# Decoder layer on 8 cores: in the first quarter of branch B's gates the u tiles run ahead of the zb tiles

**Profile.** The page is one execution under the profiler, slowest core; times in us unless marked ns, Lnnn a source line. Parts: engine busy times, 40 slices in busy tenths (PEclk is TensorE's granted clock), DMA queues, the critical chain, the costliest instruction groups (busy, mean ns, idle before and its releaser), DMA issues.

```text
span 715.0 us, 11468 instructions; the slowest of 8 cores (710.2 to 715.0 us)
## 1 busy us (share of the span) xinstructions
PE 647.3 (91%) x3226; PEld 287.1 (40%) x3226; DVE 403.5 (56%) x642; ACT 397.3 (56%) x684; POOL 261.8 (37%) x266
## 2 busy tenths in 40 slices
PE   2798978989989988999999999879999999999993
PEld 0243333434434544444444343324444444444441
DVE  4856667713344588888888888702222222224776
ACT  0456765764542388887778888883222222223664
POOL 3654235614540123211111111003445443453886
PEclk9999999999999999999999999999999999999997
DMA  8973033301211100010000000000644343411634
GB/s 245 301 253 95 23 95 115 119 0 60 89 60 60 31 2 2 2 60 1 2 2 1 1 1 1 1 1 1 206 177 165 116 138 121 169 59 31 236 148 177
DMA packets 26637, 60.15 MB, mean 84 GB/s; under 512 B 3152, under 2 KB 14928, under 8 KB 26448
## 3 DMA queue, kind: packets, MB, share of 16 engines
q1 hardware_dynamic: 26144, 58.96, 25.3%
q10 hardware_dynamic: 432, 0.45, 0.3%
HBM read 48.85 MB, written 8.39 MB: 80 GB/s over the span
## 4 chain that ended last, share of the span: by engine, by line
PE 77%; ACT 6%; issue 6%; DMA 5%; DVE 5%; POOL 1%; DVEq 0%; SPq 0%; ACTq 0%; POOLq 0%
PE ps L666 29%; PE ps L901 9%; PE ps L952 8%; PE ps L866 7%; PE ps L914 6%; PE ps L808 4%; PE ps L940 4%; PE ps L936 4%; DMA wst<-xTc 4%; ACT tmp L1092 3%; PE ps L681 2%; DMA wst<-w_v 1%; PE ps L904 1%; ACT tmp L1098 1%; PE ps L869 1%
## 5 line engine op out<-in xcount | busy, mean ns | idle before, releaser
L666 PE MATMUL ps<-xTb,wbf 128*128 128x512 bf16 x896 | 206.4, 383 | 7.8 <-ACT tmp L1070 3.4
L1092 ACT ACTIVATE tmp<-ps 128x512 bf16<-128x512 f32 (+1 forms) x320 | 159.2, 531 | 40.3 <-PE ps L901 17.8
L666 PEld LDWEIGHTS ps<-xTb,wbf 128*128 128x128 bf16 x896 | 86.3, 98 | 111.0 <-issue 11.6
L901 PE MATMUL ps<-qT,kT 97*128 97x512 bf16 (+1 forms) x320 | 109.0, 345 | 18.6 <-ACT tmp L1092 14.5
L1302 DVE TENSOR_REDUCE mx<-ps 128x2 f32<-128x1024 f32 x96 | 113.5, 1215 | 5.0 <-PE ps L866 3.0
L914 PE MATMUL ps<-tmp,Vp 128*128 128x512 bf16 (+1 forms) x320 | 102.7, 346 | 0.2
L1326 DVE SCALAR_TENSOR_TENSOR Vp<-Vp,ps 128x512 f32<-128x512 f32 x32 | 22.0, 688 | 126.6 <-PE ps L940 126.6
L866 PE MATMUL ps<-kT,qT 96*128 96x512 bf16 (+2 forms) x320 | 88.9, 347 | 2.2 <-DVE mx L1302 2.0
L616 POOL TENSOR_TENSOR tmp<-tmp,ZA 128x512 f32<-128x512 f32 x16 | 20.2, 1265 | 190.2 <-ACT tmp L1101 187.3
L1306 DVE TENSOR_REDUCE mx<-ps 128x1 f32<-128x128 f32 (+3 forms) x128 | 56.6, 484 | 34.1 <-PE ps L869 33.5
L628 POOL TENSOR_TENSOR kT<-Vp 128x512 bf16<-128x512 f32 x32 | 40.5, 1267 | 87.1 <-DVE Vp L1328 87.1
(11 more groups left out here) (149 smaller groups left out, 849.4 us busy)
## 6 DMA issues: line engine op xcount, KB each, us to landing
wst<-w_g SPq DMA_DIRECT2D x36, 512.0 KB, 3.8
out<-xTb SPq DMA_DIRECT2D x15, 512.0 KB, 2.8
wst<-w_o SPq DMA_DIRECT2D x8, 512.0 KB, 5.1
qT<-x SPq DMA_DIRECT2D x8, 512.0 KB, 4.9
wst<-xTc SPq DMA_DIRECT2D x7, 512.0 KB, 8.6
qT<-xTc SPq DMA_DIRECT2D x6, 512.0 KB, 10.2
wst<-w_v SPq DMA_DIRECT2D x4, 512.0 KB, 5.8
qT<-nmT SPq DMA_DIRECT2D x128, 0.2 KB
```

Source lines behind the costliest of these rows:

```text
L666: i = e.matmul(dst, lhsT=lhsT[:, dk, :], rhs=xTb[:, dk, ts(tc)], start=dk == 0, stop=dk == 7)
L901: i = e.matmul(ps[:, slot % 2, c0:512], lhsT=kT[0:97, h, j * 128:(j + 1) * 128], rhs=qT[0:97, h, c * 512 + c0:(c + 1) * 512], start=True, ...
L1092: e.activation(out=PT[slot % NP][:, c0:512], in_=ps[:, slot % 2, c0:512], func=AF.Exp, scale=QSCALE).then_inc(a_exp, 1)
```

**Timings so far.**

| what | value |
|---|---|
| median of 3 runs | 718.57 us (716.12 to 718.64) |
| the profiled execution | 716.52 us |
| span of its slowest core (core 0) | 715.0 us (the 8 cores: 710.2 to 715.0) |
| TensorE busy in the span | 647.3 us (91%) |
| ScalarE busy | 397.3 us (56%) |
| VectorE busy | 403.5 us (56%) |
| GpSimd busy | 261.8 us (37%) |
| TensorE's share of the chain that ended last | 77% |

**Computes.**

```python
h = jnp.einsum('bsd,dn->bsn', x, w_in[l]) + b_in[l]
c_q, c_kv, k_pe, z_a, u, v, z_b, g_a, g_b = split_columns(h)
y_a = mla_attention(c_q, c_kv, k_pe, ...) * jax.nn.silu(z_a)
y_b = spatial_gating(u, v, ...) * jax.nn.silu(z_b)
...
def spatial_gating(u, v, ln_g, ln_b, w_s, b_s):
    u = jax.nn.gelu(u)
    v = layer_norm(jax.nn.gelu(v), ln_g, ln_b)
    ...
    mixed = jnp.einsum('gts,bcsgd->bctgd', jnp.tril(w_s), vc) + b_s.T[:, :, None]
    return u * mixed.reshape(bsz, seq, SGU_WIDTH)
```

**Modification.** The first quarter's u tiles are made first, and then its zb tiles; ScalarE's list follows. For the first four tiles of each kind the banks are exchanged (u in 0 to 2, zb in 3 to 5), with a wait each where the second quarter goes back to the old banks. The weight groups 0 and 1 are loaded in exchanged order, since the ring is filled in that order, and `group_done` follows. ScalarE's list has two table loads fewer in the gates: the silu load ahead of zb 0 (among the normalisations) and the gelu load behind zb 3 go, since gelu is still loaded from v; and zb 0 to 3 and zb 4 to 7 stand under one silu load.

```diff
--- before.py
+++ after.py
@@ -339,7 +339,7 @@
         g_in = [0] * 36
 
         def group(i):
-            g_in[i] = piece(w_g[i], 1024, ring(i), 128)
+            g_in[i] = piece(w_g[1 - i if i < 2 else i], 1024, ring(i), 128)
 
         for i in range(12 + NRING):
             group(i)
@@ -385,9 +385,19 @@
 
         QBANK, VBANK = (0, 1, 2, 3, 7, 6), (2, 3, 7, 6)
 
+        def zb_bank(n):
+
+            return n % 3 + (3 if n < 4 else 0)
+
+        def u_bank(n):
+
+            return n % 3 + (0 if n < 4 else 3)
+
         def group_done(w, i):
 
-            if i < 8:
+            if i < 2:
+                w.wait_ge(p_zb if i else p_u, 4)
+            elif i < 8:
                 w.wait_ge(p_u if i % 2 else p_zb, 4 * (i // 2) + 4)
             elif i < 12:
                 w.wait_ge(p_za, 4 * (i - 8) + 4)
@@ -835,21 +845,25 @@
                 w.wait_ge(g_cast, g_in[2 * p])
                 w.wait_ge(g_cast, g_in[2 * p + 1])
 
-                for what, tc in (("zb", 0), ("zb", 1), ("zb", 2), ("u", 0), ("u", 1), ("u", 2), ("zb", 3), ("u", 3)) if p == 0 else (
+                for what, tc in (("u", 0), ("u", 1), ("u", 2), ("u", 3), ("zb", 0), ("zb", 1), ("zb", 2), ("zb", 3)) if p == 0 else (
                         ("zb", 0), ("zb", 1), ("zb", 2), ("zb", 3), ("u", 0), ("u", 1), ("u", 2), ("u", 3)):
                     n = 4 * p + tc
                     if what == "zb":
                         if p:
                             mixed(p - 1, tc)
+                        if n < 3:
+                            w.wait_ge(a_v, V_DONE[3 + n])
+                        if 4 <= n < 7:
+                            w.wait_ge(a_u, 4)
+                        w.wait_ge(a_zb, n - 2)
+                        project(ring(2 * p if p else 1), tc, ps[:, zb_bank(n), :]).then_inc(p_zb, 1)
+                    else:
                         if n == 2:
                             w.wait_ge(a_v, V_DONE[2])
-                        w.wait_ge(a_zb, n - 2)
-                        project(ring(2 * p), tc, ps[:, n % 3, :]).then_inc(p_zb, 1)
-                    else:
-                        if n < 3:
-                            w.wait_ge(a_v, V_DONE[3 + n])
+                        if 4 <= n < 7:
+                            w.wait_ge(a_zb, 4)
                         w.wait_ge(a_u, n - 2)
-                        project(ring(2 * p + 1), tc, ps[:, 3 + n % 3, :]).then_inc(p_u, 1)
+                        project(ring(2 * p + 1 if p else 0), tc, ps[:, u_bank(n), :]).then_inc(p_u, 1)
             for tc in range(NT):
                 mixed(3, tc)
 
@@ -1039,8 +1053,17 @@
                 p, tc = divmod(n, NT)
                 w.wait_ge(p_zb, n + 1)
                 w.wait_ge(g_uz, n - 3)
-                e.activation(out=zb[tc], in_=ps[:, n % 3, :], func=AF.Silu, bias=bm[:, 12 + p:13 + p],
+                e.activation(out=zb[tc], in_=ps[:, zb_bank(n), :], func=AF.Silu, bias=bm[:, 12 + p:13 + p],
                              scale=1.0).then_inc(a_zb, 1)
+
+            def u_out(n):
+                p, tc = divmod(n, NT)
+                w.wait_ge(p_u, n + 1)
+                w.wait_ge(g_rot, 8)
+                w.wait_ge(a_nv, (0, 0, 14, 15)[n] if n < 4 else 16)
+                w.wait_ge(v_yb, n - 3)
+                e.activation(out=ub[n % 4], in_=ps[:, u_bank(n), :], func=AF.Gelu_apprx_tanh, bias=bm[:, 8 + p:9 + p],
+                             scale=1.0).then_inc(a_u, 1)
 
             for s_ in range(19):
                 if s_ < 16:
@@ -1054,22 +1077,19 @@
                     w.wait_ge(v_nv, t + 1)
                     e.activation(out=vn[:, t, :], in_=vt[t % 4], func=AF.Identity, bias=nmr, scale=rs).then_inc(a_nv, 1)
                 if s_ >= 16:
-                    zb_out(s_ - 16)
-
-            for p in range(4):
-                for tc in range(NT):
-                    if 4 * p + tc >= 3:
-                        zb_out(4 * p + tc)
+                    u_out(s_ - 16)
+            u_out(3)
+            table(AF.Silu)
+            for n in range(8):
+                zb_out(n)
+            for p in range(1, 4):
                 table(AF.Gelu_apprx_tanh)
                 for tc in range(NT):
-                    n = 4 * p + tc
-                    w.wait_ge(p_u, n + 1)
-                    w.wait_ge(g_rot, 8)
-                    w.wait_ge(a_nv, 16)
-                    w.wait_ge(v_yb, n - 3)
-                    e.activation(out=ub[n % 4], in_=ps[:, 3 + n % 3, :], func=AF.Gelu_apprx_tanh, bias=bm[:, 8 + p:9 + p],
-                                 scale=1.0).then_inc(a_u, 1)
+                    u_out(4 * p + tc)
                 table(AF.Silu)
+                for tc in range(NT):
+                    if p < 3:
+                        zb_out(4 * p + 4 + tc)
             for p in range(4):
                 for tc in range(NT):
                     n = 4 * p + tc
```

**Forecast.** ScalarE's order, with zb 3 ahead of u 0, was taken to stall TensorE; 3.54 us of stall plus 1.59 us of clock gave 5.1 us, so 713.5 us from the median 718.57; range 711.0 us to 715.5 plus 1.0 us.

**Effect.** The edit saved 0.67% of the run time.

The kernel with the change takes 711.85 us as the median of 10 runs (709.92 to 714.7); the kernel before took 717.46 us as the median of its 10 (with the three shown above). The ratio is 0.9933, with a 95% interval of 0.9911 to 0.9954. Of 717.46 us that is 4.8 us less, and by the interval 3.3 to 6.4 us. The profiled execution took 714.70 us, the longest of the ten; its spans go from 706.6 to 713.1 us by core, and core 5 is the slowest.

A forecast was written before the change was run, and what follows sets the result against it.

The forecast's parts named there:

- What bounds the kernel: Branch B's first gate quarter: TensorE idles 3.39 us before u 3, as ScalarE's list has zb 3 ahead of u 0.
- The stall, 3.54 us, and no new wait: First quarter of branch B's gates: 3.54 us go, and zb 3 keeps 1.9 us to spare.
- Rival B: The wait moves to zb 3 if gelu is loaded again between normalisations; 2 us lost, 715.5 us; chance 0.07.
- The clock in the quarter, 1.59 us on core 0, 0 to 2.71 by core: Slow tiles behind the stall in branch B's first quarter were expected to go, gaining 1.59 us on core 0.
- Rival A: Only the first quarter's idle time comes back, slower tiles come anyhow; 3.5 us gained, 715.0 us; chance 0.08.
- Branch A's gate, "likeliest 0": At the gates' end, the 3.23 us wait moves ahead; its slow tiles may change by 1.0 us either way, likeliest 0.
- The profiled execution, 711.4 us: Whole kernel: the profiled execution of 716.52 us would become 711.4 us with the 5.1 us gain.
- GpSimd, the weight groups, the exchange of banks at nothing: First quarter: GpSimd's products and casts come earlier, and exchanging weight groups moves equal bytes at equal places; nothing gained or lost.
- Rival C: The clock falls in the denser gates; 8 slow tiles would lose 13.4 us, giving 726.9 us; chance 0.04.
- Rival D: Something later is tied to a fixed time and the gain is waited out there; 718.6 us; chance 0.04.

The follow-up runs named there:

- e1: The kernel before with only zb 3 moved behind u 3 on TensorE and ScalarE; ratio to before 0.9936.
- e2: The kernel before with its stall ahead of u 3 filled by 14 matmuls whose result is not used; ratio to before 1.0004.
- e0: The change timed again with no edit; 713.04 us against 717.84 us for the kernel before, ratio 0.9930.
- e7: The change with the banks, weight order and waits of the kernel before, so only the order differs; ratio to before 0.9933.
- f3: The change with two further table loads between u 3 and zb 0 on ScalarE, timed once more; ratio to before 0.9938.

**Why the prediction was right, and where a term was off.**

The time is inside the range, and the forecast, 5.1 us or 0.7% less than the median, meets the measured 4.8 us (3.3 to 6.4).

*What bounds the kernel.* Right: ScalarE's order put u 0 behind zb 3. e1 moved that alone and got all of it.

*The stall, 3.54 us, and no new wait.* Right. The quarter was to take 20.4 us and takes 20.44; the spare time ahead of zb 3 was to be 1.9 us and is 1.85. Rival B is out: no table load came between the u tiles.

*The clock in the quarter, 1.59 us on core 0, 0 to 2.71 by core.* Right in place and size: the clock reads 1.00 there, and e2 shows that the slow tiles come from the idle time, as filling it removes them. Rival A is out as a mechanism.

*Branch A's gate, "likeliest 0".* **This step failed.** In the change and its three relatives (e0, e1, e7) this part took 0.6 to 0.8 us more than before in the mean of the cores. That is inside the 1.0 us that the prediction allowed, but it is a cost and not 0. All four are held against one execution of the kernel before; by core, 31 of their 32 took 81.84 us or more, where 6 of 8 before took 81.34 us or less. So of the 4.9 us that the quarter gained in the mean, the profiles keep 3.3 to 3.7 us to the end, and the mean spans of the timed runs 4.1 to 4.4 us. e2 removes just the clock's part, 1.3 us, and keeps 0.1 ± 0.2 us of it. What was priced as gain, 1.59 us for the clock, was thus given back in large part, and the gain of a mean core lies between the stall alone, 3.54 us, and the full sum. That the forecast of 5.1 us met the measurement so well is partly luck: the interval of the timed gain, 3.3 to 6.4 us, holds 3.5 us as well.

*The profiled execution, 711.4 us.* It was 714.70 us, since a core that came late to the gates and paid most at A's gate became the slowest. That cores differ by what lies ahead was seen in the spans, but was counted for almost nothing.

*GpSimd, the weight groups, the exchange of banks at nothing.* Right: e7 leaves the exchanges out and measures the same.

*Rival C*, the clock falling in the denser stretch, is out: on core 5 it reads 1.00 from 145.60 to 206.41 us, with 60.81 us of 60.81 busy. The peak-current limit of which the Trainium skill's "TensorE: Matmul & The Clock Gate" (Seeing it yourself) warns does not show in this stretch either. *Rival D* as it was put, something at a fixed time, was not found; but part of the gain was given back later, by another way.

Open: by what rule the second pause's cost follows from what goes before it. No run here was made to find that.

**What to carry to other kernels.**

When an engine waits for another that is itself waiting for it in turn, look for the one instruction in the wrong place: moving one tile in two lists gained as much as the whole change, with its exchange of banks, weights and tables. Lay the new order out on the measured durations and work out the spare time at the next wait; it can be checked by delaying the other engine in known steps. Count the idle time of a removed pause as gain, but don't count on the slow tiles behind it so long as there is another pause further on: take the pauses away one after the other, and look at the last one.

**What the runs showed of the hardware.**

How much a pause of TensorE costs in slow tiles is not a matter of its length alone: 2.87 us of idle time were followed by a tile of 3.57 us on core 0 and by one of 1.89 us on core 1 of the same execution, and the kernel before had 0, 1.6 or 2.7 us of it by core behind the same 3.39 us. It hangs together with what goes before: in the kernel before, core 1, whose tiles were not slow at the first pause, needed 6.68 us for branch A's first two tiles (217.41 - 210.73), core 0, whose tiles were, 5.69 us. In the mean these two tiles took 6.5 to 6.7 us with the quarter at 20.44 us (e0, e1, e7), 5.9 us at 21.90 us (f3), and 6.7 us at 23.99 us (e2).

Over the 80 core records of the ten executions that have the second pause, the part to the end of A's gate takes one of two times: 80.96 to 81.37 us or 81.83 to 82.64 us, with nothing between. Which one goes with the length of the quarter, and not steadily. It was the short time on 21 of 24 cores whose quarter took 21.90, 25.57 or 26.29 to 26.69 us, and the long time on 54 of 56 whose quarter took 20.44, 23.47 to 23.99 or 24.75 to 25.14 us. So an edit well ahead of a pause can change what the pause costs, up or down. This division was seen in the records afterwards and not tested; whether the moving does it or the earlier pause itself, these runs don't separate.
